# Router stage of a two-layer mixture-of-experts kernel: order of the shared transposes, the gather matrix and the shared down products

### What is the reference?

```python
scores = sigmoid(xf @ router_w)                      # 256 x 64
sel = scores + router_bias                           # best 4 of 8 groups, then best 8 experts
g = take(scores, top_e); g = g / g.sum(-1) * 2.5
for e in experts:                                    # 64 experts, hidden width 256
    xb = x[tokens of e]
    yb = (silu(xb @ w_gate[e]) * (xb @ w_up[e])) @ w_down[e] * gate
    acc[tokens of e] += yb
shared = (silu(xf @ sh_gate) * (xf @ sh_up)) @ sh_down
out = acc + shared                                   # then ALPHA * x + out, layer norm
```

### Which lines change?

The shared hidden activations are transposed and copied by token tile, the first tile ahead of the rank products. On VectorE the ranks come directly behind the shared hidden product and the gather matrix directly behind the ranks; the gate normalisation, the round counter and the scatter matrix come after it. The register load of the round counter moves into the middle of TensorE's gather, and on VectorE behind it. Two of the four shared down products move into the first pair, and the sums that read them with them. Three small tiles move to another place of the buffer, and the products use other PSUM banks.

```diff
-        SHARED_BANK = (4, 5, 6, 3)
+        SHARED_BANK = (4, 6, 5, 1)
 # TensorE
+                def hidden_columns(t):
+                    pe.wait_ge(sh_hid, t + 1)
+                    for k in range(2):
+                        mm = pe.transpose(ps[7][:, k * T + t * P:k * T + (t + 1) * P],
+                                          shh[:, t, :].rearrange("p (f k) -> p k f", k=2)[:, k, :], ident)
+                    mm.then_inc(sht_done, 1)
+
                 shared_gate_up(1)
+                hidden_columns(0)
 ...
-                pe.wait_ge(sh_hid, 2)
-                for t in range(NT):
-                    for k in range(2):
-                        mm = pe.transpose(...)
-                mm.then_inc(sht_done, 1)
                 pe.wait_ge(sht_read, 1)
                 pe.wait_ge(shared_down_loaded, 16)
                 for q in range(2):
                     shared_down(q)
+                hidden_columns(1)
 ...
+                pe.wait_ge(x_split, 2)
+                pe.wait_ge(S.sel_ready, 1)
+                gather(0, range(4))
                 pe.wait_ge(rounds_ready, 1)
                 last = pe.value_load(last_octet[0:1, 0:1], min_val=OCTETS - 1, max_val=ROUNDS * OCTETS - 1)
                 octets = last + 1
-                pe.wait_ge(x_split, 2)
-                shared_down(2)
-                pe.wait_ge(S.sel_ready, 1)
-                gather(0, range(KD))
+                gather(0, range(4, KD))
+                pe.wait_ge(sht_read, 2)
                 transposed_map(0, 0)
-                shared_down(3)
 # TensorE, in pair(), behind the gate and up products
+                    else:
+                        shared_down(2)
 # and behind the transposes of the pair's hidden activations
+                    else:
+                        shared_down(3)
 ...
                     if first:
-                        pe.wait_ge(S.acc_done, ACC0)
+                        pe.wait_ge(S.acc_done, ACC0 - 3)
 # ScalarE
+                def hidden_read(t):
+                    act.wait_ge(sht_done, t + 1)
+                    copy(shT[:, :, t * P:(t + 1) * P],
+                         ps[7].rearrange("p (k t) -> p k t", k=2)[:, :, t * P:(t + 1) * P]).then_inc(sht_read, 1)
                 gate_of(1)
-                act.wait_ge(sht_done, 1)
-                copy(shT, ps[7].rearrange("p (k t) -> p k t", k=2)).then_inc(sht_read, 1)
+                hidden_read(0)
+                hidden_read(1)
 # VectorE
                 shared_hidden(1)
-                link(mul(G, SC, Mk))   # and the four more of the gate normalisation
                 dve.wait_ge(rank_done, 1)
                 link(dve.scalar_tensor_tensor(rank, rk, 1.0, Mk, ALU.add, ALU.mult))
                 link(dve.tensor_scalar(rank, rank, -1.0, None, ALU.add))
+                gather_map(0)          # SelR alone
                 # round counter, rounds_ready
+                # gate normalisation
+                gathered_bank(0, 1)
                 # gate copies in Gs
-                last = dve.value_load(...)
-                selection(0)           # SelR, Sel, Gp and the ranks' next round
                 dve.wait_ge(x_split, 2)
-                for q in range(3):
-                    start_sum(q)
-                for k in range(1, KD, 2):
-                    gathered_bank(0, k)
+                gathered_bank(0, 3)
+                scatter_map(0)         # Sel, Gp and the ranks' next round
+                gathered_bank(0, 5)
+                start_sum(0)
+                gathered_bank(0, 7)
+                start_sum(1)
                 map_columns(0, 0)
-                start_sum(3)
+                last = dve.value_load(...)
 # VectorE, in the first pair
+                    else:
+                        start_sum(2)
+                        start_sum(3)
```

More of the change, by code:

```diff
@@ L81 @@
     norm2_loaded rms_in rms_out sel_ready sel16_ready selg_ready rank_next gathered xg_act xg_dve silu_done h_done ht_tr
-    ht_done st_tr st_done dn_half ys_hi ys_lo sc_done acc_done
+    ht_done st_tr st_done dn_half ys_hi ys_lo sc_done acc_done sho_done
     ''')
@@ L248, in hybrid_kernel @@
         t8 = view(misc, r0 + 672, NT, 8)
-        Mk = view(misc, r0 + 688, NT, EXPERTS)
-        gs = view(misc, r0 + 816, NT)
-        cnt = view(misc, r0 + 818, 2)
+        Mk = view(misc, 4384, NT, EXPERTS)
+        gs = view(misc, 4512, NT)
+        cnt = view(misc, 4514, 2)
         shh = view(misc, 3872, NT, F)
@@ L379, in hybrid_kernel @@
         sht_read = msem("sht_read")
-        sho_done = msem("sho_done")
         dve_own = sem("dve_own")
@@ L816, in shared_down @@
                                        sh_d[:, k, n * 512:(n + 1) * 512], start=(k == 0), stop=(k == 1))
-                    mm.then_inc(sho_done, 1)
+                    mm.then_inc(S.sho_done, 1)
                 pe.wait_ge(x1_ready, 1)
@@ L842, in _ @@
                           start=False, stop=True).then_inc(rank_done, 1)
-                pe.wait_ge(sh_hid, 2)
-                for t in range(NT):
-                    for k in range(2):
-                        mm = pe.transpose(ps[7][:, k * T + t * P:k * T + (t + 1) * P],
-                                          shh[:, t, :].rearrange("p (f k) -> p k f", k=2)[:, k, :], ident)
-                mm.then_inc(sht_done, 1)
                 pe.wait_ge(sht_read, 1)
@@ L890, in transposed_map @@
                     mm.then_inc(S.st_tr, 1)
+                pe.sem_inc(S.ht_tr, 1)
+                pe.sem_inc(S.sc_done, 4)
+                pe.wait_ge(x_split, 2)
+                pe.wait_ge(S.sel_ready, 1)
+                gather(0, range(4))
                 pe.wait_ge(rounds_ready, 1)
@@ L894, in _ @@
                 octets = last + 1
-                pe.sem_inc(S.ht_tr, 1)
-                pe.sem_inc(S.sc_done, 4)
-                pe.wait_ge(x_split, 2)
-                shared_down(2)
-                pe.wait_ge(S.sel_ready, 1)
-                gather(0, range(KD))
+                gather(0, range(4, KD))
+                pe.wait_ge(sht_read, 2)
                 transposed_map(0, 0)
-                shared_down(3)
                 def pair(o, p, opening=False, final=False):
@@ L1617, in _ @@
                 shared_hidden(1)
-                link(mul(G, SC, Mk))
[L1619 to L1622, removed]
                 dve.wait_ge(rank_done, 1)
@@ L1626, in _, with of_octet, gather_map, scatter_map @@
                 link(dve.tensor_scalar(rank, rank, -1.0, None, ALU.add))
+                slot = C("slot").unsqueeze(1).unsqueeze(1).broadcast_to([P, NT, 8, CAP])
+                def of_octet(o):
+                    return slice(8 * o, 8 * o + 8) if isinstance(o, int) else bass.ds((o % OCTETS) * 8, 8)
+                def gather_map(o):
+                    tt(SelR, slot, over(rank[:, :, of_octet(o)], CAP), ALU.is_equal).then_inc(S.sel_ready, 1)
+                def scatter_map(o):
+                    mine = rank[:, :, of_octet(o)]
+                    tt(Sel, slot, over(mine, CAP), ALU.is_equal).then_inc(S.sel16_ready, 1)
+                    dve.tensor_copy(Gp, Gs[:, :, of_octet(o), :]).then_inc(S.selg_ready, 1)
+                    dve.wait_ge(S.sel_ready, o + 1)
+                    dve.wait_ge(S.sel16_ready, o + 1)
+                    dve.tensor_scalar(mine, mine, -float(CAP), None, ALU.add).then_inc(S.rank_next, 1)
+                    dve.wait_ge(S.rank_next, o + 1)
+                def gathered_bank(o, k):
+                    dve.wait_ge(S.gathered, 8 * o + k + 1)
+                    dve.tensor_copy(XG[k], ps[2]).then_inc(S.xg_dve, 1)
+                gather_map(0)
                 link(dve.tensor_reduce(cnt[:, 0:1], ps[3][:, 2 * EXPERTS:3 * EXPERTS], AX, ALU.max))
@@ L1634, in _ @@
                 dve.sem_inc(rounds_ready, 1)
+                link(mul(G, SC, Mk))
+                link(dve.tensor_reduce(gs.unsqueeze(2), G, AX, ALU.add))
+                link(dve.reciprocal(gs, gs))
+                link(dve.tensor_scalar(gs, gs, 2.5, None, ALU.mult))
+                link(mul(G, G, gs.unsqueeze(2).broadcast_to([P, NT, EXPERTS])))
+                gathered_bank(0, 1)
                 link(dve.memset(Gs, 0.0))
@@ L1644, in _ @@
                 dve.sem_inc(S.acc_done, 4)
[L1645 to L1657, removed]
                 def map_columns(g, b):
@@ L1666, in map_columns @@
                     ins.then_inc(S.st_done, 1)
-                def gathered_bank(o, k):
-                    dve.wait_ge(S.gathered, 8 * o + k + 1)
-                    dve.tensor_copy(XG[k], ps[2]).then_inc(S.xg_dve, 1)
                 def add_rows(g, halves=range(2)):
@@ L1680, in add_rows @@
                             add(a, a, ps[SCATTER_BANK[q]]).then_inc(S.acc_done, 1)
-                last = dve.value_load(last_octet[0:1, 0:1], min_val=OCTETS - 1, max_val=ROUNDS * OCTETS - 1)
-                octets = last + 1
-                selection(0)
                 def start_sum(q):
                     t, n = q // 2, q % 2
-                    dve.wait_ge(sho_done, q + 1)
```

(13 more changed lines are left out.)

### What does the profiler show before the change?

One profiled execution on the slowest core, in us unless ns is written; L12 is line 12 of the kernel. 1 busy time (PEld: TensorE's weight loads), 2 busy tenths in 40 slices (PEclk: granted clock), 3 DMA queues, 4 the chain that ended last, 5 costly groups with the idle time before them and its releaser, 6 DMA issues.

```text
span 1356.0 us, 17656 instructions
## 1 busy us (share of the span) xinstructions
PE 1317.5 (97%) x6166; PEld 639.9 (47%) x6166; DVE 616.5 (45%) x1347; ACT 287.4 (21%) x552; POOL 0.2 (0%) x4
## 2 busy tenths in 40 slices
PE   8999989999999999999999999899999999999995
PEld 6645443434444443444386455434434443444442
DVE  2456653433434344343464566433434444344435
ACT  2333211111111111111242332111111111111111
POOL 0000000000000000000000000000000000000000
PEclk9999999999999999999999999999999999999998
DMA  5834729999999999999747327499999999999993
GB/s 200 334 124 156 305 76 388 412 409 415 414 413 413 414 415 413 413 413 414 293 166 296 123 111 301 146 409 414 412 413 413 415 413 413 413 415 414 413 412 149
DMA packets 95612, 457.46 MB, mean 337 GB/s; under 512 B 6208, under 2 KB 6608, under 8 KB 75984
## 3 DMA queue, kind: packets, MB, share of 16 engines
q1 hardware_dynamic: 94960, 454.76, 83.9%
q10 hardware_dynamic: 608, 2.11, 0.4%
HBM read 455.79 MB, written 1.06 MB: 337 GB/s over the span
## 4 chain that ended last, share of the span: by engine, by line
PE 87%; DMA 5%; DVE 5%; ACT 1%; issue 1%; SPq 1%; DVEq 0%
PE ps L918 30%; PE ps L861 9%; PE ps L953 8%; PE psA L953 7%; PE psA L877 6%; PE ps L745 6%; DMA wbuf<-in_exp_w_up 5%; PE ps L741 4%; PE psA L786 4%; PE psA L807 2%; PE ps L877 2%; PE ps L705 2%; PE psA L933 2%; DMA stage<-in_w_in 1%; PE psA L886 1%
## 5 line engine op out<-in xcount | busy, mean ns | idle before, releaser
L918 PE MATMUL ps<-wbuf,XT 128*64 128x512 f32 x1024 | 230.8, 593 | 1.3 <-DMA wbuf<-in_exp_w_up 1.2
L918 PE MATMUL ps<-wbuf,misc 128*64 128x512 f32 x1024 | 230.7, 593 | 0.0
L1706 DVE SCALAR_TENSOR_TENSOR misc<-misc,ps 128x256 f32<-128x256 f32 x64 | 30.8, 481 | 379.6 <-ACT misc L1202 379.6
L918 PEld LDWEIGHTS ps<-wbuf,XT 128*64 128x64 f32 x1024 | 73.4, 137 | 148.4 <-issue 144.1
L918 PEld LDWEIGHTS ps<-wbuf,misc 128*64 128x64 f32 x1024 | 73.5, 137 | 146.5 <-issue 146.5
L861 PE MATMUL ps<-SelR,X 128*128 128x512 f32 x512 | 129.5, 405 | 2.7 <-DVE misc L1670 1.7
L1248 DVE TENSOR_TENSOR ACC<-ACC,psA 128x512 f32<-128x512 f32 x192 | 125.6, 681 | 1.6 <-DVE X L1281 0.2
L953 PE MATMUL ps<-wbuf,misc 128*64 128x512 f32 x512 | 124.0, 605 | 0.0
L953 PE MATMUL psA<-wbuf,misc 128*64 128x512 f32 x512 | 120.7, 592 | 0.0
L877 PE MATMUL psA<-Y,SelT 128*128 128x512 f32 x384 | 116.6, 412 | 0.0
L745 PE MATMUL ps<-stage,XT 128*128 128x512 f32 x256 | 114.2, 601 | 0.0
(11 more groups left out here) (274 smaller groups left out, 1126.3 us busy)
## 6 DMA issues: line engine op xcount, KB each, us to landing
wbuf<-in_exp_w_gate SPq DMA_DIRECT2D x128, 1024.0 KB, 15.2
wbuf<-in_exp_w_up SPq DMA_DIRECT2D x128, 1024.0 KB, 18.4
wbuf<-in_exp_w_down SPq DMA_DIRECT2D x64, 2048.0 KB, 17.1
stage<-in_w_in SPq DMA_DIRECT2D x12, 2048.0 KB, 8.1
stage<-in_w_out SPq DMA_DIRECT2D x8, 1024.0 KB, 6.7
rowp<-in_rows SPq DMA_DIRECT2D x4, 1024.0 KB, 7.5
stage<-in_w_in SPq DMA_DIRECT2D x2, 1024.0 KB, 4.9
rowp<-decay_rows ACTq DMA_DIRECT2D x4, 512.0 KB, 9.6
```

The lines of the kernel that those rows point to most:

```text
L918: mm = pe.matmul(ps[0][64 * e:64 * e + CAP, :], XG[k][:, CAP * (2 * p + e):CAP * (2 * p + e + 1)], wgu[b][:, e, :, k, :], start=(k == 0), ...
L1706: dve.scalar_tensor_tensor(Hh, HS, gslot, ps[0][:, F:2 * F], ALU.mult, ALU.mult)\
```

### How fast was the old version?

| what | value |
|---|---|
| median of the timed runs | 1355.78 us |
| profiled execution, its own time | 1357.75 us |
| its span | 1356.0 us |
| TensorE busy | 1317.5 us (97%) |
| VectorE busy | 616.5 us (45%) |
| ScalarE busy | 287.4 us (21%) |
| DMA over the span | 337 GB/s |
| an octet of the first layer in the middle of its experts (378.00 to 437.50 us) | 59.50 us, TensorE busy 59.50, 414 GB/s |
| chain that ended last, by engine | PE 87%, DMA 5%, DVE 5% |

### What was predicted before the run?

The prediction took TensorE and the weight transfers both to run almost without a gap in the expert stage. It summed 2 x 1.9 + 1.0 = 4.8 us, from 1355.8 to 1351.0 us, range 1346.5 to 1355.5 us.

### Did it help?

About level: a run takes 0.29% less time than it did.

| | before | after |
|---|---|---|
| median of 18 timed runs each | 1355.65 us | 1351.42 us |
| lowest to highest | 1352.9 to 1358.34 | 1349.43 to 1354.45 |
| span of the profiled execution | 1356.0 us | 1348.9 us |

The ratio after to before is 0.9971, with a 95% interval of 0.9965 to 0.9978: 4.2 us faster. The two profiled executions differ by 7.1 us. 1.5 us of that is no effect of the change: one group of 16 matrix products in layer two's mixer, whose code is the same in both kernels, took 8.56 us in the profile of before and 7.03 in that of after.

A forecast was written before the change was run, and what follows sets the result against it.

The forecast's parts named there:

- The main cause: Expert stage: what acts is how much earlier the first expert pair starts and how much TensorE work is pushed into it.
- The start of the first pair: Layer one, router stage: first expert pair at about 195.2 us instead of 199.24, 4.0 us earlier.
- The start of the shared products: Layer one, router stage: transposes by tile start the shared down products about 1.9 us earlier, at about 180.3 us.
- the end of the second transposes: Layer one, ahead of the gather: two shared products and the second transposes last until 184.2 us.
- The loss behind ScalarE's table load: In the gather: about 1.5 us lost because ScalarE's 1.28 us table load and second token tile copy come late.
- The 0.7 us for the register load: In the middle of the gather: the register load costs about 0.7 us.
- What the pair takes back: First pair: two moved products cost 3.6 us, less the waits of 1.00 and 0.48 us they fill, so 2.1 us.
- What TensorE keeps: Router stage and first pair of each layer: TensorE keeps a gain of 1.9 us per layer.
- What the transfers do: Expert stage: transfers restart 4.0 us earlier, so most of the 1.2 us wait for upward weights goes, adding 1.0 us.
- The strongest counter-case: In the gather: VectorE delays each odd bank by over 1 us, first pair only 1 us earlier, carrying 2.1 more; 1358 us.

### Why was the prediction right, and where two of its terms were not?

**The time.** 1351.0 us was forecast and 1351.42 measured, ratio 0.9971 (0.9965 to 0.9978), inside the range of 1346.5 to 1355.5 and in the band within 0.5% that got the chance of 0.74. The main cause is the one argued: between the router and the first pair's down products TensorE stands still less, 2.2 us instead of 4.9 in layer one, and its chain there is shorter by 3.4 us in layer one and 3.1 in layer two. But two terms of the sum were off, in opposite directions, and they cancelled. That the sum came within 0.4 us of the measured time is luck.

**The start of the first pair.** It was put at 195.2 us, 4.0 us earlier than the 199.24 of before; measured 194.25, 5.0 us earlier. The start of the shared products (about 180.3 forecast, 180.23 measured) and the end of the second transposes (184.2, 184.16) were close. The loss behind ScalarE's table load was put at 1.5 us and was 1.01. The 0.7 us for the register load in the middle of the gather did not appear as a wait: the remaining 24 products of the gather ran in 6.31 us, and 20 of them had taken 5.15 us before. An idle stretch of 0.77 us did appear at another place, just ahead of the first pair, where the fourth shared product had covered it before; the forecast had no term for it.

**What the pair takes back.** The two products moved into it were to cost 3.6 us less the waits of 1.00 and 0.48 us that they fill, 2.1 us. Measured, the pair starts 5.0 us earlier and its down products 3.3 us earlier, so about 1.7 us came back.

**What TensorE keeps: the mis-sized term.** The forecast left TensorE 1.9 us per layer, 4.0 us at the pair's start less 2.1 taken back. The traces show 3.4 us in layer one and 3.1 in layer two, 6.5 us together. With a sixth of the loop's weight transfers cut in both kernels, so that TensorE never waits for expert weights, the difference between them was 6.3 us (1354.17 and 1347.83 us, 5.2 to 7.3 by resampling the runs). That confirms the traces' figure on runs that were timed.

**What the transfers do: the step that failed.** The forecast added 1.0 us, because the transfers restart 4 us earlier and most of the 1.2 us wait for weights should go. They did restart 5.0 us earlier (198.21 instead of 203.21 us), and yet the wait grew to 1.9 us. The head start did not last. The first pair's downward weights can be reloaded only once its down products are through, so that load was issued at 209.09 instead of 212.38 us: 3.3 us earlier, no more than TensorE itself had gained. Added up over the stretches of the two profiles, the transfers of after led by 4.9 us at the first megabyte, 3.8 us at the tenth, 3.2 us at the thirtieth, and 3.1 us at the end of layer one's loads. TensorE's own lead was 3.3 us at the first down products, a little more than that, and its wait at the last pair grew by 0.3 us in layer one and 0.4 in layer two. In the middle of a layer nothing makes up for that: TensorE asks for 423 GB/s (an estimate from 25.2 million bytes in 59.5 us) and the transfers moved 414, as before. The Trainium skill (HBM Reference, Specifications (TRN2)) puts a core that streams alone at about 425 GB/s, bounded by its DMA engines; the 414 GB/s at a full share here agree with a bound of that kind.

**How much the transfers take.** By the times, 4.2 of the 6.3 us were left with the full transfers, so 2.1 us went to the memory side, where the forecast had it give 1.0. Resampling the runs gives 0.2 to 3.5 us for that figure. The two profiles show 0.9 us of it: 0.7 us more waiting for expert weights, and 0.2 us for the next layer's input weights. They differ by 7.1 us, of which 1.5 is the slower mixer of before, and the 5.6 us left are 6.5 less 0.9. What makes up the rest of the 2.1 us, if it is more than chance, stays open.

**Which part of the change does it.** No part that was tried alone does it. These runs undid one part of the changed kernel each, or kept one part only:

| kernel | us | ratio to before |
|---|---|---|
| the whole change | 1351.42 | 0.9971 |
| without the two products moved into the pair | 1352.29 | 0.9976 |
| without the transposes by tile | 1353.97 | 0.9986 |
| without both of these, VectorE's order alone | 1354.83 | 0.9993 |
| without the early gather matrix | 1358.26 | 1.0014 |
| the early gather matrix alone | 1355.35 | 1.0000 |

The transposes by tile alone and the moved products alone were not run. Differences of under 1 us in this table are within the intervals, so the share of the moved products is not shown by the times; the traces put it at 1.5 us in layer one. The run without the early matrix also paid for a slower clock behind the wait that it opened, so its distance is not the worth of the matrix alone.

The gather can start only when the matrix is there and the shared products ahead of it are through, and it gets past its first two banks only as ScalarE and VectorE copy them out. Before, all three came within a few us of one another (matrix 188.18, products 187.6, VectorE's first copy 191.44 us), so moving one exposed the next.

**The strongest counter-case** was that VectorE, with a comparison and sums between the banks, delays each odd bank by over 1 us (1358 us). It did not happen: after the one wait of 1.01 us for ScalarE the gather ran through. It does happen in neighbouring forms. With the matrix alone moved ahead, the copy of VectorE's first bank stayed at 191.34 us, and nothing was gained. With the two products put back ahead of the pair, VectorE's second copy held the gather for 0.68 us.

### What carries over to other kernels?

When a start depends on several engines that finish close together, list the time of each before moving one: the gain of the first move is only the distance to the second. A gain on one engine in a stage that runs level with the transfers has to be counted against their rate as well, and a head start of the transfers lasts only as far as every later load can be issued earlier too. Cutting a part of the transfers in both kernels (here 6.3 against 4.2 us) shows that they take something back; its size needs many runs. Work moved into another stage's waits costs only what doesn't fit into them, but what it leaves behind can become an idle stretch (here 1.01 and 0.77 us).

### What did the runs show of the hardware?

An idle stretch can cost more than its length. With the gather matrix late TensorE stood still for 3.35 us, and for the 4 us after it the granted clock was 0.57 and 0.58: mostly the lower of its two levels, 1.2 instead of 2.4 GHz. The 32 products of the gather took 9.76 us with hardly a wait between them. In the run with VectorE's order alone 1.44 us of work in 3.40 us was followed by a clock of 0.57, and 12 products took 7.11 instead of 5.42 us.

It need not cost that. In layer two's mixer two waits of 0.69 and 1.15 us stand ahead of 16 products in the profiles of both kernels. Before, they were followed by a granted clock of 0.79 from 762 to 770 us and 8.56 us for the products; after, the clock kept 1.00 and the products took 7.03. Of the nine profiles of this case three have the slow form there (8.41 to 8.56 us), with and without the change, and six the fast one. So a comparison of two single profiles carries this as noise: here 1.5 of the 7.1 us.

ScalarE's table load took 1.28 us in each profile, which is what the Trainium skill states (ScalarE: Activation LUTs, What ACT_TABLE_LOAD costs: about 1283 ns). From the end of the copy ahead of it to the end of the load the profile of after shows 1.68 us (184.57 to 186.25).
